# Layer-norm second moment of a conv trunk: squares of v kept in fp32 and added in groups by VectorE ahead of TensorE

## The diff under test

The squares are written in fp32, into space of the buffer `sq`. VectorE adds groups 0 to 3 and 4 to 7, then adds the four results in pairs into a bf16 tile of two groups; `stat` sums that by two products in place of eight. The square of block e - 3 and the store of v stand after the first b eviction of step e (those of block 5 after the second of step 7), in place of the end of step e - 1, and the statistics of block e - 3 after the third column part, in place of the second.

```diff
-        sqph = part(creg, 32 * US + 16 * S, S, 8)
+        sqv = sq[:].rearrange("r k n -> r (k n)")[:, 0:16 * S].bitcast(F32).rearrange("r (k n) -> r k n", k=8)
+        sqsum = part(creg, 32 * US + 16 * S, S, 2)
...
             def stat(g, e):
...
-                q.wait_ge(a_vsq, 8 * n + e + 1)
+                q.wait_ge(v_sp, 8 * n + e + 1)
                 for gr in range(8):
-                    first, end = e == 0 and gr == 0, e == NQ - 1 and gr == 7
-                    q.matmul(out=ps[7][:, a:S], lhsT=PM[:, 12, :], rhs=vph[e % 2][:, gr, a:], start=first, stop=end,
-                             skip_group_check=True)
-                    mm = q.matmul(out=ps[7][:, S + a:2 * S], lhsT=PM[:, 12, :], rhs=sqph[:, gr, a:], start=False,
-                                  stop=end, skip_group_check=True)
+                    mm = q.matmul(out=ps[7][:, a:S], lhsT=PM[:, 12, :], rhs=vph[e % 2][:, gr, a:],
+                                  start=(e == 0 and gr == 0), stop=(e == NQ - 1 and gr == 7), skip_group_check=True)
+                for i in range(2):
+                    mm = q.matmul(out=ps[7][:, S + a:2 * S], lhsT=PM[:, 12, :], rhs=sqsum[:, i, a:], start=False,
+                                  stop=(e == NQ - 1 and i == 1), skip_group_check=True)
                 mm.then_inc(m_stat, 1)
...
                         for c in range(3):
                             proj_ab(g, e, c)
-                            if c == 1 and e >= 3:
+                            if c == 2 and e >= 3:
                                 stat(g, e - 3)
...
             def square_v(g, e):
                 n = 8 * conv_no(g) + e
                 q.wait_ge(v_ph, 4 * n + 4)
-                q.wait_ge(m_stat, n)
+                q.wait_ge(v_sp, n)
                 a = zs(g)
-                q.activation(out=sqph[:, :, a:], in_=vph[e % 2][:, :, a:], func=AF.Square).then_inc(a_vsq, 1)
+                q.activation(out=sqv[:, :, a:], in_=vph[e % 2][:, :, a:], func=AF.Square).then_inc(a_vsq, 1)
...
                             tanh_b(g, e, c)
+                            if c == 0 and e >= 3:
+                                square_v(g, e - 3)
+                                v_out(g, e - 3)
+                            if c == 1 and e == 7:
+                                square_v(g, 5)
+                                v_out(g, 5)
                         shuffle_u(q, g, e, range(4, 8))
-                        square_v(g, e - 2)
-                        v_out(g, e - 2)
...
+            def square_sums(g, e):
+                n, a = 8 * conv_no(g) + e, zs(g)
+                q.wait_ge(a_vsq, n + 1)
+                q.tensor_tensor(out=sqv[:, 0:4, a:], in0=sqv[:, 0:4, a:], in1=sqv[:, 4:8, a:],
+                                op=ALU.add).then_inc(v_s4, 1)
+                q.wait_ge(v_s4, n + 1)
+                q.wait_ge(m_stat, n)
+                q.tensor_tensor(out=sqsum[:, :, a:], in0=sqv[:, 0:2, a:], in1=sqv[:, 2:4, a:],
+                                op=ALU.add).then_inc(v_sp, 1)
...
+                            if c == 0 and e >= 3:
+                                square_sums(g, e - 3)
                             if (e, c) == (7, 1):
                                 evict_v(g, 5)
                         if e < 7:
                             evict_v(g, e - 2)
+                    square_sums(g, 5)
                     evict_v(g, 6)
+                    square_sums(g, 6)
                     evict_v(g, 7)
+                    square_sums(g, 7)
                     ln_var(g)
```

More of the change, by code:

```diff
@@ L245, in build_program @@
         vreg = sb("vreg", [128, 8 * TT], BF16)
-        creg = sb("creg", [128, 32 * US + 24 * S], BF16)
+        creg = sb("creg", [128, 32 * US + 18 * S], BF16)
         cwreg = sb("cw", [128, 4 * 4 * NJ * 128], BF16)
@@ L289, in build_program @@
             sem, ("a_sq", "a_lg", "a_r", "a_tanh", "a_sz", "a_uT", "a_vsq", "a_mu2", "a_lnl", "a_lnr", "a_y", "a_hi", "a_ho"))
-        v_bs, v_hn, v_fin, v_u, v_ph, v_fold, v_var, v_nmr, v_n1, v_n2, v_gate, v_pg, v_add, v_x = map(
-            sem, ("v_bs", "v_hn", "v_fin", "v_u", "v_ph", "v_fold", "v_var", "v_nmr", "v_n1", "v_n2", "v_gate", "v_pg",
+        v_bs, v_s4, v_sp, v_hn, v_fin, v_u, v_ph, v_fold, v_var, v_nmr, v_n1, v_n2, v_gate, v_pg, v_add, v_x = map(
+            sem, ("v_bs", "v_s4", "v_sp", "v_hn", "v_fin", "v_u", "v_ph", "v_fold", "v_var", "v_nmr", "v_n1", "v_n2", "v_gate", "v_pg",
                   "v_add", "v_x"))
```

## The computation

```python
def layernorm(x, g, b):
    mu = jnp.mean(xf, axis=-1, keepdims=True)
    var = jnp.mean(jnp.square(xf - mu), axis=-1, keepdims=True)
    y = (xf - mu) * lax.rsqrt(var + LN_EPS)

def conformer_conv_branch(h, w_in, dw, dw_b, ln_g, ln_b, w_out):
    p = jnp.einsum('bsd,de->bse', h, w_in)
    a, b, z = jnp.split(p, 3, axis=-1)
    u = a * jax.nn.sigmoid(b)
    u = causal_depthwise_conv(u, dw) + dw_b          # width 31
    u = layernorm(u, ln_g, ln_b)
    u = jax.nn.silu(u) * jax.nn.silu(z)
    return jnp.einsum('bse,ed->bsd', u, w_out)
```

## Baseline

| | before |
|---|---|
| median of 3 runs | 1994.58 us (1992.64 to 2267.7) |
| profiled execution | 1997.39 us, span of its slowest core 1995.8 us |
| spans of the 8 cores | 1982.5 to 1995.8 us |
| granted TensorE clock | 0.992 to 0.995 |
| TensorE matmul busy | 1912.6 us, 96% of the span |
| VectorE busy | 898.1 us, 45% |
| ScalarE busy | 812.9 us, 41% |
| GpSimd busy | 656.1 us, 33% |

### One profiled run, no edit

One profiled execution on the slowest core, in us unless ns is written; L12 is line 12 of the kernel. 1 busy time (PEld: TensorE's weight loads), 2 busy tenths in 40 slices (PEclk: granted clock), 3 DMA queues, 4 the chain that ended last, 5 costly groups with the idle time before them and its releaser, 6 DMA issues.

```text
span 1995.8 us, 35127 instructions; the slowest of 8 cores (1982.5 to 1995.8 us)
## 1 busy us (share of the span) xinstructions
PE 1912.6 (96%) x12025; PEld 1069.5 (54%) x12176; DVE 898.1 (45%) x1415; ACT 812.9 (41%) x1377; POOL 656.1 (33%) x492
## 2 busy tenths in 40 slices
PE   5999999989999999999999999999999999999997
PEld 1565445556445556544556644545654455664453
DVE  2334813533742643481352283364248135228335
ACT  4115533312645522553342363552255334236333
POOL 4562140156110069214017411106921401741100
PEclk9999999999999999999999999999999999999999
DMA  9667422557842348752245573324875224553312
GB/s 214 126 142 146 105 49 48 86 118 161 217 95 41 51 93 211 194 147 48 43 72 110 111 226 64 50 41 102 213 198 143 48 43 71 115 123 83 64 28 116
DMA packets 183129, 217.42 MB, mean 109 GB/s; under 512 B 114256, under 2 KB 125648, under 8 KB 179632
## 3 DMA queue, kind: packets, MB, share of 16 engines
q0 software_dynamic: 51888, 116.32, 31.0%
q1 hardware_dynamic: 53504, 72.69, 12.9%
q10 hardware_dynamic: 77568, 26.16, 5.7%
HBM read 238.67 MB, written 38.34 MB: 139 GB/s over the span
## 4 chain that ended last, share of the span: by engine, by line
PE 86%; DMA 4%; DVE 3%; ACTq 3%; issue 2%; ACT 2%; SPq 0%; DVEq 0%
PE ps L475 21%; PE ps L533 21%; PE ps L414 19%; PE ps L489 11%; PE ps L433 6%; PE ps L402 3%; ACTq L359 3%; DMA vd<-creg 2%; PE ps L512 2%; PE ps L450 1%; PE ps L452 1%; DMA wr<-w 1%; DMA creg<-creg 1%; ACT tmp L635 1%; DVE x L823 1%
## 5 line engine op out<-in xcount | busy, mean ns | idle before, releaser
L1028 POOL TENSOR_TENSOR cw<-band,prm_sb 128x2560 bf16<-128x2560 f32 x96 | 451.1, 4721 | 209.3 <-PE ps L433 97.0
L1019 POOL DMA_DIRECT2D wr<-w x308 | 165.7, 544 | 1027.2 <-PE ps L475 413.2
L414 PE MATMUL ps<-slot,wr 128*128 128x512 bf16 (+3 forms) x2258 | 471.3, 364 | 20.8 <-DVE rb L841 8.5
L475 PE MATMUL ps<-slot,wr 128*128 128x512 bf16 (+4 forms) x2258 | 467.6, 356 | 2.6
L414 PEld LDWEIGHTS ps<-slot,wr 128*128 128x128 bf16 x2304 | 225.7, 99 | 245.2 <-issue 41.2
L475 PEld LDWEIGHTS ps<-slot,wr 128*128 128x128 bf16 x2304 | 214.2, 97 | 191.6 <-issue 0.2
L905 DVE SCALAR_TENSOR_TENSOR slot<-ps,bs,slot 128x512 bf16<-128x512 f32 (+2 forms) x144 | 99.9, 695 | 353.6 <-ACT slot L666 320.9
L533 PE MATMUL ps<-vreg,wr 128*128 128x512 bf16 (+3 forms) x1152 | 229.8, 359 | 8.2 <-DVE x L924 6.6
L666 ACT ACTIVATE slot<-ps 128x512 bf16<-128x512 f32 (+4 forms) x288 | 156.7, 549 | 193.9 <-PE ps L475 192.2
L841 DVE SCALAR_TENSOR_TENSOR creg<-tmp,ps 128x512 bf16<-128x512 f32 (+3 forms) x126 | 80.1, 636 | 340.9 <-ACT tmp L635 325.3
L489 PE MATMUL ps<-wr,slot 128*128 128x512 bf16 x1032 | 227.6, 379 | 1.3
(11 more groups left out here) (64 smaller groups left out, 1385.5 us busy)
## 6 DMA issues: line engine op xcount, KB each, us to landing
wr<-w POOLq DMA_DIRECT2D x308, 256.0 KB, 5.5
vd<-creg ACTq DMA_DIRECT2D x48, 352.0 KB, 5.1
vreg<-vd SPq DMA_DIRECT2D x48, 352.0 KB, 4.1
wr<-wps POOLq DMA_DIRECT2D x48, 256.0 KB, 10.9
x<-x POOLq DMA_DIRECT2D x8, 1024.0 KB, 10.9
band<-band SPq DMA_DIRECT2D x48, 160.0 KB, 4.8
creg<-creg SPq DMA_DIRECT2D x168, 45.0 KB, 2.5
creg<-creg ACTq DMA_DIRECT2D x168, 45.0 KB, 2.5
```

The costliest lines, as they stand in the source:

```text
L414: mm = q.matmul(out=o[:, 0:wab(g, c)], lhsT=wr[:, w, k * 128:k * 128 + 128], rhs=hn(g, c)[:, k, lo(g, c):], start=(k == 0), stop=(k == NQ ...
L475: mm = q.matmul(out=o[:, 0:wzo(g, c)], lhsT=wr[:, w, k * 128:k * 128 + 128], rhs=hn(g, c)[:, k, zo(g, c):], start=(k == 0), stop=(k == NQ ...
L1019: q.dma_start(out=wr[:, n % NS, :], in_=piece).then_inc(d_w[n % NS], 16)
L1028: q.tensor_tensor(out=cw[2 * (e % 2) + h].rearrange("r g (c i) -> r g c i", i=P), in0=half_band.rearrange("r (g i) -> r g i", i=P).unsquee ...
```

## A guess before measuring

The prediction took TensorE, busy for 96% of the span, to bound the kernel. It wrote 1994.6 - 21.5 (products) - 7 (waits) + 3 (sums) = 1973 us and predicted 1972 us, range 1962 to 1983.

## On the chip

New time over old: 1.026, so slower.

The changed kernel takes 2051.24 us (median of 4 runs, 2048.84 to 2051.61) against 1994.58 us before. The ratio on record is 1.026 with a 95% interval of 1.024 to 1.029 (the two medians alone give 1.028): slower. In the profiled executions the median core of each die takes 2045.1 and 2044.4 us, before 1987.6 and 1989.1 us.

The account below looks back on a forecast made before the run.

Parts of the forecast that it names:

- the price of the additions: Two fp32 additions a block on VectorE: estimated 0.84 and 0.42 us, 1.3 us with the hand-over.
- the six products of squares taken out of a block: TensorE's statistics: six of 16 products a block removed, 70 to 76 ns each over 48 blocks, 21.5 us saved.
- the earlier square and store of v: Block 5's square and store right after its eviction: should end two waits per convolution layer, 7 us counted of 9.7.
- both waits that it named: End of each convolution layer: statistics waiting for the square, 7.9 us; taps waiting for VectorE, 1.8 us.
- the sums of the last block alone: Block 7, where the chain to the sums about equals TensorE's other work: 0.5 us in six layers, 3 us added.
- The rival it named: Sums holding up the next u on VectorE in all 48 blocks: about 2035 us; slower by over 2% given 0.03.

## Looking back

### Why the prediction was wrong

**The main cause.** The forecast was 1972 us, a gain; the kernel took 2051 us, 1.026 times the time before. The cause is contention between VectorE and GpSimd: the two new additions read both operands from SBUF, and such an addition does not run while GpSimd builds the banded weights, an instruction of 4.7 us, often two in a row. With the two additions replaced by one reduction that reads a single operand, in the same place in VectorE's queue, the kernel took 1981.8 us in its profiled execution against 2048.8, although the reduction needs 2.6 us in every block. With the additions kept and only GpSimd's builds shortened (one of 20 matrices from the third block of a layer on), it took 1981.2 us. In the changed kernel every one of the 38 additions that overlap a build ends 0.36 to 0.76 us behind the end of one. The Trainium skill states this rule in "SBUF — State Buffer", section "Who interferes with whom": a VectorE instruction with two SBUF inputs contends with a GpSimd instruction that reads SBUF, and a reduction does not contend on trn2. The runs agree: additions of 0.83 to 13.9 us, reductions of 2.4 to 2.7 us.

**The step that failed: the price of the additions.** The prediction took 1225 ns for 1024 fp32 elements from the layer norm's own stage, scaled it to 0.84 and 0.42 us, and took 1.3 us a block as their whole price. Left alone the additions do take about that, 0.89 and 0.53 us at the full width of 704 and 352 elements. But the row came from a stage in which GpSimd only issues DMAs, and was carried into one in which GpSimd's builds take 9.4 us of every block of about 13.7 us. There the first addition averages 2.86 us and takes up to 13.9. The trace of the kernel before could not show it: VectorE's instructions during the builds, the making of u and the eviction above all, take one of their operands from PSUM, and the 96 evictions of 352 columns that overlap a build take 0.51 to 0.53 us like the 32 others. What could be read was that GpSimd is at work in just this stage, and that the new instruction is the first there with two SBUF inputs.

**Where it reached TensorE.** Most blocked additions cost nothing: in one conv layer four first additions of 3.3 us made TensorE wait 0.2 us or less each. Of the 70.1 us of waits for evictions and statistics, 58.5 sit in eight places. In each of the six layers the second addition of block 4 starts about when a build does, lasts some 5 us, and delays the eviction that the taps (the conv's products) of block 5 need, 5.8 to 7.0 us; in two layers one addition of almost 14 us delays the statistics by 10.7 and 10.8 us. Before, the two places together waited 9.7 us.

**The clock, which the sum left out.** After such a wait of 6 us TensorE ran 6.4 us at a granted clock of 0.54, most of it at 1.2 GHz; sixteen 384-column products took 4.96 us there, 2.76 us elsewhere. The mean clock fell from 0.993 to 0.980; by that alone 2.0% of 2047 us, 41 us, would be lost, against 14 before. But part of the time at 1.2 GHz lies in the waits themselves, when there was nothing to slow down: on the slowest core TensorE was busy for 46.6 us of it, before for 22.7. At half speed that is 23 us lost against 11, so some 12 us of the slowdown are estimated to be clock, beside the waits.

**What was right.** The prediction gave 21.5 us for the six products of squares taken out of a block. With the new places and two products, and nothing added on VectorE, the median core took 1952.3 us against 1976.3 with all eight: 24 us. It gave 7 us for the earlier square and store of v. With these places alone, and the squares in two buffers, the kernel took 0.991 times the time before (0.989 to 0.993), the median core 12 us less, and both waits that it named were gone.

**What the sums cost when nothing blocks them.** The prediction put 0.5 us a layer, 3 us in all, on the sums of the last block alone, because elsewhere there was time enough. For additions that are not blocked the size was near the mark: in the fourth conv layer the stretch from the first tap to the end of the last statistics product takes 85.1 us with two products of squares and no sums, 85.5 with the two additions and GpSimd's builds shortened, 88.8 with the reduction and 96.0 in the changed kernel (slowest core of each). The kernel with short builds still took 1972.2 and 1975.2 us on its median cores, and not 1952.3 like the one without sums, in the main because the same stretch took 91.7 to 96.4 us in its third and fifth layers, where evictions waited for the store of an earlier v (5.3 and 4.7 us on the slowest core); why those stores were late is open. The reduction, never blocked but 2.6 us long, made TensorE wait 5.8 us for the statistics and 15.7 us for evictions behind it, and so gave back nearly all that the products saved: median cores of 1976.9 us with it, 1952.3 without.

**The rival it named.** It priced the sums standing ahead of the next u at 48 x 1.3 us, about 2035 us, and gave slower by over 2% a chance of 0.03. The direction and the queue were right, the mechanism was not: with a reduction of 2.6 us a block the time was still below that of the kernel before, so that 2035 us and the measured 2051 lie close by luck. Had it asked what the additions would take while a build runs, the chance could hardly have been so small.

**The sum, by the median of the cores:** 1988 us before; 12 less by the places; 24 less by the products; 25 more with reductions of 2.6 us, never blocked; 68 more with the blocked additions in their place: 2045.

**A slip in the sum.** 1994.6 - 21.5 - 7 + 3 is 1969.1 us; the 1973 written is 1994.6 - 21.5 alone, without the other two terms. Both lie in the stated range, and neither comes near 2051.

**Left open:** why the additions of almost 14 us did not start in the gap of 1.5 us between two builds, in which GpSimd issued DMAs, while the other blocked first additions ended 0.69 to 0.76 us behind the end of the build that they had met. The run with the first addition alone repeats it: in the same two layers, block 1's addition took 13.9 and 13.2 us.

### To carry to other kernels

Before a new VectorE instruction with two SBUF operands is priced, read what GpSimd does in that stage; if it computes on operands in SBUF there, the price is at least the rest of the instruction that runs, and here it was up to 13.9 us for 0.89 us of work. A form that reads only one operand from SBUF, such as the reduction here, can take nearly twice as long alone (2.6 us against 1.4) and still win. And where an engine's queue has an eviction behind the new work, the price is set by the few worst cases, plus the clock that TensorE loses after each long wait.

### What was not expected of the hardware

One blocked VectorE addition outlasted two of GpSimd's build pairs: it started at 758.11 in the first, which ended at 760.31, and ended at 772.04, behind the second, which ended at 771.28. GpSimd's builds themselves did not grow, 4721 ns on average before and 4722 after. And a reduction of four-element groups out of 1408 fp32 elements took 2.6 us, half again the 1.7 us worked out from an addition of 1024 (1225 ns).
